# The last expert of a mixture kernel: its tiles written out one by one, the output norms laid between the steps of its second tile, and its own rows normed last

### What does this kernel compute?

```python
def hier_moe(x, ...):
    ...
    for e in range(N_EXPERTS):
        h = jax.nn.silu(xt @ w_gate[e]) * (xt @ w_up[e])
        y = y + gate[:, e:e + 1] * (h @ w_down[e])
    return y.reshape(Bsz, T, D)

def trunk(x, ...):
    ...
        x = layer_norm(DEEPNORM_ALPHA * x + m, ln1_g[l], ln1_b[l])
        x = layer_norm(DEEPNORM_ALPHA * x + hier_moe(x, ...), ln2_g[l], ln2_b[l])
```

### What does the change do?

The last expert is no longer a case of the tile loop. Its first tile (`last_first`), its second (`last_second`), the case of only one (`last_alone`) and tiles from the third on (`last_further`) are written out, with branches between them. The signal by which the row tiles are read back (`sums_ready`) is now given in the first of these tiles, when all experts before have added theirs. The ten norms run in plain order; three start during the first tile's part, the others follow between and behind the steps of the second tile. The last expert no longer adds to `acc_dram`: the rows of its tiles are gathered into `own_rows`, its results are added there, and both sets are normed (the first as the tenth norm, the second in steps of its own) and stored indirectly, each by one store over the prompt's output and one over the sample's, after all nine row tiles are stored. The norms share one pair of PSUM banks instead of two. The loops of all other experts do the same work as before.

```diff
 
         x1c = [RAW[:, i * D:(i + 1) * D] for i in range(8)] + [RAW[:, OFF_BC:OFF_BC + D]]
+        own_rows = [MIX[:, i * D:(i + 1) * D] for i in range(2)]
         bc_g2, bc_b2 = RAW[:, OFF_BC + D:OFF_BC + 2 * D], RAW[:, OFF_BC + 2 * D:OFF_BC + 3 * D]
...
-        EARLY = 5
-        NORMS = list(range(EARLY)) + [NT, NT - 1] + list(range(EARLY, NT - 1))
-        LAST_AT = EARLY
+        NORMS = list(range(NT + 1))
 
         def norm_rows(k):
 
             return P if NORMS[k] == NT else rows_of(NORMS[k])
 
         def norm_row(k):
-            return (xg if NORMS[k] == NT else x1c[NORMS[k]])[0:norm_rows(k)]
+            return (own_rows[0] if NORMS[k] == NT else x1c[NORMS[k]])[0:norm_rows(k)]
 
         def normed(k):
-            b = 2 if k % 2 == 0 else 0
-            return PS[0:norm_rows(k), b:b + 2, :].rearrange("p b n -> p (b n)")
+            return PS[0:norm_rows(k), 2:4, :].rearrange("p b n -> p (b n)")
+
+        own_normed = PS[:, 2:4, :].rearrange("p b n -> p (b n)")
...
-        def expert_tiles(eng, tile):
+        def expert_tiles(eng, tile, last_first, last_second, last_alone, last_further):
 
             eng.wait_ge(S("counts_ready"), 2)
 
                 tile(last, e, splits)
             with eng.Fori(0, NE - 1) as e:
                 one(e, True)
-            one(NE - 1, None)
+
+            first, last = first_last(eng, NE - 1)
+            last_first(first)
+            with eng.If(first < last):
+                last_second(nc.s_assert_within(first + 1, 1, MAXT - 1, skip_runtime_bounds_check_because=
+                                               "first + 1 is at most the expert's last tile"))
+                with eng.If(first + 1 < last):
+                    with eng.Fori(1, last - first) as j:
+                        last_further(nc.s_assert_within(first + 1 + j, 1, MAXT - 1, skip_runtime_bounds_check_because=
+                                                        "first + 1 + j is at most the expert's last tile"), j)
+            with eng.Else():
+                last_alone(first)
...
-                if i == NT:
-                    sp.wait_ge(S("last_summed"), 16)
-                    continue
+            for i in range(NT):
                 M = rows_of(i)
-                sp.dma_start(x1c[i][0:M], acc_dram[i * P:i * P + M, :]).then_inc(S(f"x1_back{i}"), 16)
+                sp.dma_start(x1c[i][0:M], acc_dram[i * P:i * P + M, :]).then_inc(S(f"tile_loaded{i}"), 16)
             for k, i in enumerate(NORMS):
                 if i < NT:
                     sp.wait_ge(S("out_ready"), k + 1)
                     sp.dma_start(ys if i == NT - 1 else yp[i * P:(i + 1) * P, :], x1c[i][0:rows_of(i)]
-                                 ).then_inc(S("early_stored" if i < EARLY else "stored"), 16)
-            sp.wait_ge(S("early_stored"), 16 * EARLY)
-            sp.wait_ge(S("stored"), 16 * (NT - EARLY))
-            sp.wait_ge(S("last_stored"), 16)
+                                 ).then_inc(S("early_stored"), 16)
+            sp.wait_ge(S("early_stored"), 16 * NT)
...
+            def gather_own(t, h, j=None):
+                pool.tensor_copy(own_at[h].bitcast(U32), table[:, ds(t, 1)]).then_inc(S("own_index"), 1)
+                pool.wait_ge(S("own_index"), 1 if h == 0 else 2 * j + 3)
+                pool.tensor_tensor(own_at_sample[h].bitcast(I32), own_at[h].bitcast(I32), before_sample, ALU.add
+                                   ).then_inc(S("own_index"), 1)
+
+            def own_sums(h):
+                pool.indirect_dma_start(own_rows[h], None, acc_dram,
+                                        bass.IndirectOffsetOnAxis(ap=own_at[h].bitcast(U32), axis=0),
+                                        bounds_check=TOK - 1, oob_is_err=False).then_inc(S("own_rows_in"), 16)
+
+            def store_own(h):
+                for out, at, n in ((yp, own_at[h], SEQ), (ys, own_at_sample[h], NS)):
+                    pool.indirect_dma_start(out, bass.IndirectOffsetOnAxis(ap=at.bitcast(U32), axis=0), own_rows[h], None,
+                                            bounds_check=n - 1, oob_is_err=False).then_inc(S("own_stored"), 16)
+
+            def next_rows(t):
+                pool.wait_ge(S("xe_turned"), t + 2)
+                gather(t + 2)
+                pool.wait_ge(S("rows_in"), 16 * t + 48)
+                pool.wait_ge(S("gate_rows_in"), 16 * t + 48)
+                keep_gates(t + 2)
+                index(t + 3)
...
+            def last_first(t):
+                gather_own(t, 0)
                 pool.wait_ge(S("y_stored"), 16 * t + 16)
-                pool.tensor_copy(scat, table[:, ds(t, 1)]).then_inc(S("scatter_index"), 1)
-                pool.wait_ge(S("scatter_index"), t + 1)
                 pool.tensor_tensor(carrier[:, 2:3], epsc, epsc, ALU.add).then_inc(S("sums_ready"), 1)
-                pool.wait_ge(S("rows_in"), 16 * t + 32)
-                pool.wait_ge(S("gates_in"), t + 2)
+                pool.wait_ge(S("sums_ready"), 1)
+                pool.wait_ge(S("own_index"), 2)
+                wait_lo(pool, NE - 1, 4)
+                own_sums(0)
+                next_rows(t)
+                pool.wait_ge(S("ln2_rows"), 32)
+
+            def last_second(t):
+                gather_own(t, 1, 0)
+                pool.wait_ge(S("own_index"), 4)
+                own_sums(1)
+                for k in range(NT + 1):
+                    add_shift(k)
+                pool.wait_ge(S("out_ready"), NT + 1)
+                pool.wait_ge(S("early_stored"), 16 * NT)
+                store_own(0)
+                pool.wait_ge(S("own_ready"), 1)
+                store_own(1)
+                pool.wait_ge(S("own_stored"), 64)
...
                 pool.wait_ge(S("y_stored"), 16 * t + 16)
                 pool.wait_ge(S("gate_rows_in"), 16 * t + 48)
                 keep_gates(t + 2)
                 index(t + 3)
-            pool.wait_ge(S("counts_ready"), 2)
-            _first, last = first_last(pool, NE - 1)
-            expert_tiles(pool, tile)
-
-
-            for k in range(1, NT + 1 - 2):
-                add_shift(k)
-            pool.wait_ge(S("out_ready"), LAST_AT + 1)
-            pool.wait_ge(S("early_stored"), 16 * EARLY)
-            pool.indirect_dma_start(yp, bass.IndirectOffsetOnAxis(ap=scat, axis=0), xg, None,
-                                    bounds_check=EARLY * P - 1, oob_is_err=False).then_inc(S("last_stored"), 16)
+            expert_tiles(pool, tile, last_first, last_second, last_alone, last_further)
...
+            def y_copy(t, e, j=None):
                 act.wait_ge(S("unit_used"), 6 * t + 6)
-                act.wait_ge(S("y_stored"), 16 * t + 16)
+                if j is None:
+                    act.wait_ge(S("y_stored"), 16 * t + 16)
+                else:
+                    act.wait_ge(S("own_added"), j + 1)
                 act.wait_ge(S("gates_in"), t + 1)
                 act.activation(yrow, PS[:, 5:7, :].rearrange("p b n -> p (b n)"), ACT.Copy,
                                scale=gates[:, ds(t * NE + e, 1)]).then_inc(S("y_copied"), 1)
...
+            def dev(k):
+                q, M = k % 2, norm_rows(k)
+                act.wait_ge(S("stats2"), k + 1)
+                act.activation(sd[q][0:M], mv[q][0:M, 1:2], ACT.Sqrt, bias=epso[0:M]).then_inc(S("stdev2"), 1)
+
+            def norm(k):
+                q, M = k % 2, norm_rows(k)
+                act.wait_ge(S("norm2"), 2 * (k + 1))
+                if k >= 1:
+                    act.wait_ge(S("out_scaled"), k)
+                act.activation(normed(k), norm_row(k), ACT.Identity, bias=nmr[q][0:M], scale=rstd[q][0:M]
+                               ).then_inc(S("out_normed"), 1)
...
+            def last_first(t):
+                tile(t, NE - 1, None)
+                act.activation(warm, epso, ACT.Sqrt).then_inc(S("tail_warm"), 1)
+                dev(0)
+                norm(0)
+                dev(1)
+                y_copy(t, NE - 1)
+                norm(1)
+                dev(2)
+
+            def last_second(t):
+                silu(t, 0)
+                norm(2)
+                he_hi(t, 0)
+                silu(t, 1)
+                dev(3)
+                he_hi(t, 1)
+                norm(3)
+                for k in range(4, NT + 1):
+                    dev(k)
+                    norm(k)
+                    if k == 5:
+                        y_copy(t, NE - 1, 0)
+                act.wait_ge(S("own_stats"), 1)
+                act.activation(sd[2], mv[2][:, 1:2], ACT.Sqrt, bias=epso).then_inc(S("own_dev"), 1)
+                act.wait_ge(S("own_scales"), 2)
+                act.wait_ge(S("out_scaled"), NT + 1)
+                act.activation(own_normed, own_rows[1], ACT.Identity, bias=nmr[2], scale=rstd[2]
+                               ).then_inc(S("own_normed"), 1)
...
+            def norm_stats(k, t):
+                r = norm_row(k)
+                if k == NT:
+                    dve.wait_ge(S("own_added"), 1)
+                else:
```

(261 more changed lines are left out.)

3 lines of the change are left out of this document (removed).

### What did one profiled run look like?

The page is one execution under the profiler, slowest core; times in us unless marked ns, Lnnn a source line. Parts: engine busy times, 40 slices in busy tenths (PEclk is TensorE's granted clock), DMA queues, the critical chain, the costliest instruction groups (busy, mean ns, idle before and its releaser), DMA issues.

```text
span 888.4 us, 12833 instructions
## 1 busy us (share of the span) xinstructions
PE 819.6 (92%) x4258; PEld 712.6 (80%) x4259; DVE 593.0 (67%) x737; ACT 442.0 (50%) x495; POOL 353.3 (40%) x315
## 2 busy tenths in 40 slices
PE   6999999999999999389999999999999999999930
PEld 6999999998788886278887878888888888888820
DVE  4099999966675564899888983139821541956287
ACT  5211232546632222538898884248923543857143
POOL 1423564472000000057765554236632442655354
PEclk9999999999999999589999999999999999999975
DMA  8211111103547321759999998239982473892466
GB/s 293 55 48 47 48 47 48 34 14 115 217 181 284 131 95 78 163 223 361 390 384 376 370 392 311 47 62 357 391 270 40 128 268 60 291 374 45 93 194 239
DMA packets 61502, 167.96 MB, mean 189 GB/s; under 512 B 8531, under 2 KB 27183, under 8 KB 57382
## 3 DMA queue, kind: packets, MB, share of 16 engines
q1 hardware_dynamic: 52406, 144.64, 44.2%
q0 software_dynamic: 9072, 23.01, 12.0%
HBM read 145.01 MB, written 28.83 MB: 196 GB/s over the span
## 4 chain that ended last, share of the span: by engine, by line
PE 83%; DVE 9%; DMA 5%; issue 2%; ACT 1%; SPq 0%; ACTq 0%; DVEq 0%
PE PS L1655 29%; PE PS L1408 20%; PE PS L1672 14%; PE PS L1587 10%; PE PS L1386 5%; DMA RAW<-in_w_up 4%; PE PS L1558 2%; DVE C L1160 2%; PE PS L1435 1%; PE PS L1475 1%; DVE BIG L344 1%; DVE RAW L1325 1%; PE PS L1539 1%; DVE BIG L403 1%; DMA F<-in_x_prompt 1%
## 5 line engine op out<-in xcount | busy, mean ns | idle before, releaser
L1655 PE MATMUL PS<-BIG,TH 128*128 128x512 f32 x1248 | 296.1, 393 | 1.7 <-issue 1.7
L1655 PEld LDWEIGHTS PS<-BIG,TH 128*128 128x128 f32 x1248 | 233.5, 189 | 49.6 <-issue 1.8
L1408 PE MATMUL PS<-BIG,WD 128*128 128x352 f32 x1080 | 177.3, 325 | 0.0
L1408 PEld LDWEIGHTS PS<-BIG,WD 128*128 128x128 f32 x1080 | 174.9, 188 | 0.9
L344 DVE TENSOR_TENSOR BIG<-RAW,BIG 128x2048 fp32r<-128x2048 f32 x64 | 145.0, 2288 | 21.9 <-ACT BIG L978 21.9
L1672 PE MATMUL PS<-WD,TH 128*128 128x512 f32 x624 | 155.7, 399 | 3.1 <-DVE TH L1362 3.1
L1672 PEld LDWEIGHTS PS<-WD,TH 128*128 128x128 f32 x624 | 113.6, 189 | 25.6 <-issue 3.2
L978 ACT ACTIVATE BIG<-RAW 128x2048 fp32r<-128x2048 f32 x64 | 119.2, 1908 | 18.4 <-PE PS L1587 7.9
L296 DVE SCALAR_TENSOR_TENSOR PS<-RAW,C,PS 128x512 f32<-128x512 f32 x174 | 115.3, 742 | 0.0
L1587 PE MATMUL PS<-BIG,WD 128*128 128x512 f32 (+1 forms) x432 | 100.6, 392 | 1.8 <-DVE BIG L403 1.8
L1587 PEld LDWEIGHTS PS<-BIG,WD 128*128 128x128 f32 (+1 forms) x432 | 76.7, 179 | 22.6 <-issue 1.3
(11 more groups left out here) (216 smaller groups left out, 878.6 us busy)
## 6 DMA issues: line engine op xcount, KB each, us to landing
RAW<-in_w_gate SPq DMA_DIRECT2D x64, 512.0 KB, 6.6
RAW<-in_w_up SPq DMA_DIRECT2D x64, 512.0 KB, 10.7
MIX<-in_w_down SPq DMA_DIRECT2D x32, 1024.0 KB, 11.0
F<-in_w_in SPq DMA_DIRECT2D x17, 512.0 KB, 4.0
F<-in_x_prompt SPq DMA_DIRECT2D x10, 512.0 KB, 4.7
x_rows<-F SPq DMA_DIRECT2D x9, 512.0 KB, 2.7
sum_rows<-F SPq DMA_DIRECT2D x9, 512.0 KB, 3.6
RAW<-in_w_out SPq DMA_DIRECT2D x4, 1024.0 KB, 6.3
```

Of the source, the lines that this page charges most:

```text
L1408: mm = pe.matmul(bank(3 * q + g, GRP), win[:, q, ws, c, :], xT[:, xs_, c, g * GRP:(g + 1) * GRP], start=(c == 0 and ws + xs_ == 0), stop=( ...
L1655: mm = pe.matmul(bank(h), xe[:, xs_, c, :], w, start=(c == 0 and xs_ + ws == 0), stop=(c == KD - 1 and xs_ == 1))
```

### How fast was the old version?

| | |
|---|---|
| time, median of 3 runs | 890.18 us (889.09 to 892.25) |
| profiled execution, span | 888.4 us |
| PE busy in the span | 819.6 us, 92% |
| DVE busy in the span | 593.0 us, 67% |
| 852.0 to 865.0 us: busy PE, DVE, ACT, POOL | 0.00, 12.76, 6.65, 11.12 us |
| 865.0 to 880.0 us: busy PE, DVE, ACT, POOL | 0.00, 14.62, 6.30, 9.77 us |
| 880.0 to 888.4 us: busy PE, DVE, ACT, POOL | 0.00, 3.76, 1.21, 0.62 us |

### What was expected?

VectorE was taken to bound the last 36 us with ten norms; four norms (11.4 us) come off, new work leaves some 5 us, so the span ends about 883.5 against 888.4 us. Predicted time 885 us, range 881 to 890 us.

### What happened to the run time?

New time over old: 1.0029, so close to no change.

The changed kernel takes 892.66 us (median of 20 runs, 890.66 to 896.13) against 890.29 us before: a ratio of 1.0029, with a 95% interval of 1.0020 to 1.0038. It is slower by 2.4 us where 5 us less were forecast. From there to the end it is 71.99 us before and 74.39 us after: the whole difference lies in this stretch.

A forecast was written before the change was run, and what follows sets the result against it.

The forecast's parts named there:

- The norms start some 15.6 us earlier: Last expert: rows read back one tile earlier, by about 830 us; norms, before from 847.95 us, start when VectorE is free, 832.3 us.
- Four norms, 11.4 us, come off the end: VectorE's end: three norms before the second tile's steps and one among them, so 11.4 of the 15.6 us are won.
- new work takes some of it back: Same path: one more normed set (2.8 us), one more add, final scaling and shift of about 1.2 us each.
- VectorE's last shift at about 877 us: End of VectorE's work, from a walk through the engines that put the end of span at about 883.5 us.
- the terms that are written out: VectorE's end: a 2.8 us set, two 3.5 us adds, 1.2 us scaling and shift, replacing a 4.3 us add and 2.5 us shifts.
- the walk: Through the engines to the end: last shift about 877 us, end about 883.5 against 888.4 us, some 5 us left.
- An add between two SBUF tiles takes about 3.5 us beside GpSimd's shifts: VectorE's two adds of rows to results: about 3.5 us each, where such an add took 4.3 us before.
- The second tile is held up by about 2 us: Last expert's second tile: VectorE's norms delay its steps by 2 us; more than that belonged to the slower case.
- The end follows the last store's landing: End of kernel: last indirect store, behind three others on GpSimd's queue, lands 3.2 us after issue; end about 883.5 us.
- The way to a slower kernel: End: norms delay the second tile over 2 us, four stores land in over 6 us each, about 893 us; slower had 0.14.

### Why was the prediction wrong?

The kernel was forecast at 885 us, within 881 to 890 us, and took 892.66 us. The main cause: GpSimd, which had been off the path, became the engine that closes the kernel, and it closes with a DRAIN, an instruction of 7.3 us that the profile doesn't count as busy. In the kernel before, GpSimd's only late store was issued by 880.6 us and SyncE waited for the landing, so the DRAIN ran beside VectorE's last work and ended 0.2 us ahead of SyncE. In the changed kernel GpSimd issues four indirect stores of the last expert's rows (two sets of rows, one per tile, each over the prompt's and the sample's output) behind its last shift, waits for their landing itself, and only then drains, when nothing is left to hide it. The norms were done 8.3 us earlier, the tail, from VectorE's last operation to the end, grew from 3.3 to 14.0 us, and 10.7 less 8.3 is the 2.4 us by which the kernel became slower. The tail of 14.0 us is made of 2.2 us in which the first set's stores are still being issued, 2.55 us for the other two, 1.7 us until they have landed, 7.34 us of DRAIN, and 0.2 us to the end.

This is shown from both sides. With the four stores left out, the changed kernel took 886.86 us, 0.3% less than the kernel before, with the same norms and the same second tile. With the wait for its one late store moved from SyncE to GpSimd, the kernel before took 892.03 us instead of 890.28 us, nearly as long as the changed one. With the wait for the four stores moved from GpSimd to SyncE and nothing else, the changed kernel's DRAIN could start 1.8 us earlier, and the end came 1.8 us earlier in its trace. No run leaves the DRAIN itself out.

Point by point:

- *The norms start some 15.6 us earlier.* Right: 15.2 us, counted from the last expert's first matmul.
- *Four norms, 11.4 us, come off the end, and new work takes some of it back; VectorE's last shift at about 877 us.* The place came out: counted from the last expert's first matmul, 877 us was 60.6 us, and measured were 60.4 us. But it isn't the sum of the terms that are written out. They give 12.2 us of new work for 6.8 us of old, so VectorE's end 6.0 us earlier; the walk had about 8 us, and measured were 8.3 us. The two adds of own rows took 5.6 us instead of 7.0, and the first of them ran beside the second tile's matmuls.
- *An add between two SBUF tiles takes about 3.5 us beside GpSimd's shifts.* Near in size for the second, too long for the first: 2.38 and 3.26 us, and 2.38 to 3.34 us for the first of them over the runs; VectorE's last shift, also between SBUF tiles but with no shift of GpSimd beside it, took 1.23 us. What sets the length stands in the traces: in all twelve such adds of the seven profiled kernels, that of 4.3 us in the kernel before too, the add ended 1.08 to 1.09 us behind the end of the last GpSimd shift that ran beside it. So an add costs what is left of GpSimd's row of shifts, and nearly its own full length on top. The GPSIMD Engine Reference of the Trainium skill, Specifications, says that GpSimd shares its SBUF interfaces with VectorE and that VectorE instructions with two SBUF inputs are among those that contend; these rows agree. The scaling, which reads one operand from PSUM, stayed at 1.17 us.
- *The second tile is held up by about 2 us.* Right: its matmuls took 18.8 us instead of 17.05 us. They ended 24 us before VectorE, and with the four stores left out the kernel was faster although that tile ended no earlier.
- *The end follows the last store's landing, 3.2 us behind its issue, at 883.5 us.* This step failed. The landing itself was near (2.8 us in the median, 2.4 us for the last store, and GpSimd went on 1.7 us behind the last issue's end). What was put at nothing is GpSimd's DRAIN: the wait for the landing now stood on GpSimd, and the DRAIN behind it. The forecast had a tail of 6.5 us behind VectorE; it was 14.0 us, and 7.3 us of the 7.5 us between them are the DRAIN.
- *The way to a slower kernel: stores that land in over 6 us, about 893 us.* The time is nearly the measured one, by luck, for the mechanism is another: the stores landed in 2.8 us, and the second tile was delayed by 1.75 us.

The trace of before held the answer, but not among the rows that the forecast is built from. A DRAIN isn't counted as busy, so neither the profile's page nor its chain of waits names it; it stands only among the operations of the line that closes the block, with 9.43 us there.

How much of the tail could have been avoided, by moved parts: with the wait for the landing given to SyncE the end came 1.8 us earlier, with the first set scaled ahead of the second set's statistics 1.7 us earlier counted from VectorE's end (0.5 us in all). Without the two stores over the sample's output it was 1.7 us counted from VectorE's end (0.8 us in all), less than the 2.6 us of their issue, since the landing of the last prompt store, until then partly hidden behind the next issue, then had to be waited for. Each of these is read from one trace. The two moves together were not tried.

### What carries over to other kernels?

Before work is moved to the end of an engine, look up how long that engine takes to close, not only how long the work takes: the end of a kernel is the latest of all engines' ends, and a closing step that was hidden comes into view as soon as its engine finishes last. In this kernel GpSimd must have issued its last instruction some 7.5 us before the end, and the wait for a landing cost nothing on SyncE, which had time left, but 1.8 to 2.0 us of the kernel's time on GpSimd. And count a won stretch to the end of the span, not to the end of the engine that was the limit before.

### What did the runs show of the hardware?

GpSimd's closing DRAIN took 7.0 to 7.35 us in all seven profiled kernels, counted from the end of the engine's last work or wait: 7.18 us before, 7.34 us after, 7.01 us some 38 us behind the last indirect transfer, 7.18 us behind a single store. It doesn't stand for the landing of the stores, since it took as long when all had landed before it began. SyncE's took 7 ns. The Trainium skill, VectorE: DVE Perf Modes, section "The DRAIN you can't avoid", speaks of boilerplate DRAINs of about 12 ns on all five engines; SyncE's agrees, GpSimd's does not, and here the measurement decides. The DRAINs of the other three engines are recorded over the end of their own work, 1.0 to 3.2 us, and can't be compared. The DRAIN that GpSimd runs at the start of the kernel took 0.19 us, so the length isn't the instruction's own.

The length goes with how many indirect transfers the whole program has issued from GpSimd, not with how many stand at the end. Their queue in the changed kernel, in the kernel before, and in the changed kernel without the four stores (packets, MB, share):

```profile
q0 software_dynamic: 9360, 23.36, 11.6%
...
q0 software_dynamic: 9072, 23.01, 12.0%
...
q0 software_dynamic: 8784, 22.45, 11.3%
```

These are 84, 82 and 80 transfers. With 84 the DRAIN took 7.34 to 7.35 us (three kernels), with 82 it took 7.18 us (three kernels, of which one had two late stores and two had one), with 80 it took 7.01 us. That is 0.08 us for each transfer. Carried down to none, an estimate far outside the counts that were run, it would make some 6.5 of the 7.0 us; that the count is the cause, and whether a kernel with few such transfers closes quickly, was not tried and stays open.
